# A decoder layer on eight cores: four stages woven into two, and attention's row sums and evictions moved to ScalarE

**Profiler page.** The page is one execution under the profiler, slowest core; times in us unless marked ns, Lnnn a source line. Parts: engine busy times, 40 slices in busy tenths (PEclk is TensorE's granted clock), DMA queues, the critical chain, the costliest instruction groups (busy, mean ns, idle before and its releaser), DMA issues.

```text
span 1733.2 us, 26865 instructions; the slowest of 8 cores (1711.9 to 1733.2 us)
## 1 busy us (share of the span) xinstructions
PE 1330.5 (77%) x9736; PEld 762.1 (44%) x9736; DVE 710.5 (41%) x1767; ACT 520.9 (30%) x1021; POOL 171.3 (10%) x202
## 2 busy tenths in 40 slices
PE   2787299986877766549536945489599999999998
PEld 1343145544656656414213434344255544555543
DVE  2344444423777731313134059956322222222255
ACT  4445423344666620000234333323211100111122
POOL 4000010003333300010220000000001000010000
PEclk9898599997555555569766966679799999999999
DMA  9953032001011013454750085564445130072022
GB/s 236 148 122 89 12 51 26 2 4 32 20 20 26 8 50 97 138 122 137 134 110 1 1 200 166 180 224 168 61 58 78 17 49 1 1 109 36 9 86 111
DMA packets 115984, 135.98 MB, mean 78 GB/s; under 512 B 20750, under 2 KB 96734, under 8 KB 113775
## 3 DMA queue, kind: packets, MB, share of 16 engines
q1 hardware_dynamic: 60047, 100.17, 19.5%
q0 software_dynamic: 55808, 34.10, 15.1%
HBM read 150.91 MB, written 18.58 MB: 98 GB/s over the span
## 4 chain that ended last, share of the span: by engine, by line
PE 63%; DVE 13%; DMA 11%; issue 6%; ACT 4%; POOL 1%; SPq 1%; DVEq 0%; ACTq 0%; POOLq 0%
PE ps L377 34%; PE ps L2291 9%; PE ps L378 5%; PE ps L1033 2%; DVE Kt_at L2072 2%; DMA ndel_s<-Sn_ds 2%; DMA xin_b<-x_p 2%; DMA u_d<-upad_bu 1%; PE ps L1289 1%; PE ps L761 1%; DMA S_ds<-sdel 1%; DVE msm_at L1951 1%; PE ps L438 1%; DVE Sn_ds L1752 1%; DVE msm_at L1929 1%
## 5 line engine op out<-in xcount | busy, mean ns | idle before, releaser
L377 PE MATMUL ps<-hT_m,wsl_m 128*128 128x512 bf16 (+1 forms) x840 | 175.3, 348 | 3.5 <-ACT zT_m L1238 3.5
L2282 DVE TENSOR_TENSOR aT_f<-ps,sgf_f 128x416 bf16<-128x416 f32 (+1 forms) x110 | 64.7, 589 | 260.1 <-PE ps L378 260.1
L2291 PE MATMUL ps<-wdn_f,aT_f 128*128 128x512 bf16 (+1 forms) x748 | 162.1, 379 | 3.4 <-DVE aT_f L2282 2.1
L377 PE MATMUL ps<-hT_m,wg_f 128*128 128x416 bf16 (+1 forms) x770 | 153.6, 340 | 13.5 <-DMA wu_f<-w_up 13.5
L2273 ACT ACTIVATE sgf_f<-ps 128x416 f32<-128x416 f32 (+1 forms) x110 | 56.7, 515 | 330.5 <-PE ps L378 330.5
L377 PE MATMUL ps<-hT_m,wu_f 128*128 128x416 bf16 (+1 forms) x770 | 153.6, 340 | 0.0
L2291 PEld LDWEIGHTS ps<-wdn_f,aT_f 128*128 128x128 bf16 (+1 forms) x748 | 71.7, 97 | 93.6 <-issue 8.8
L377 PEld LDWEIGHTS ps<-hT_m,wg_f 128*128 128x128 bf16 x770 | 75.5, 98 | 73.6 <-issue 15.4
L438 PE MATMUL ps<-idb_m,nxn_m 128*128 128x128 bf16 (+1 forms) x424 | 41.6, 258 | 83.6 <-DVE nxn_m L422 26.8
L377 PEld LDWEIGHTS ps<-hT_m,wsl_m 128*128 128x128 bf16 x840 | 71.4, 100 | 77.6 <-issue 14.0
L377 PEld LDWEIGHTS ps<-hT_m,wu_f 128*128 128x128 bf16 x770 | 75.7, 98 | 59.9 <-issue 1.4
(11 more groups left out here) (365 smaller groups left out, 2475.2 us busy)
## 6 DMA issues: line engine op xcount, KB each, us to landing
Kt_at<-cmk SPq DMA_DIRECT2D x32, 512.0 KB, 5.1
Vt_as<-cmv SPq DMA_DIRECT2D x16, 1024.0 KB, 8.7
Z_bu<-u_d SPq DMA_DIRECT2D x64, 135.0 KB, 3.2
xin_b<-x_p SPq DMA_DIRECT2D x16, 512.0 KB, 12.3
S_ds<-sdel SPq DMA_DIRECT2D x32, 256.0 KB, 3.1
xr_o<-x_p SPq DMA_DIRECT2D x16, 512.0 KB, 3.7
y_p<-x_x SPq DMA_DIRECT2D x16, 512.0 KB, 2.6
wdn_f<-w_down POOLq DMA_DIRECT2D x4, 1408.0 KB, 16.3
```

What stands on the lines that cost most here:

```text
L377: pe.e.matmul(out, lhsT=lhs(kc), rhs=rhs(kc), start=(kc == 0), stop=False)
L2282: dve.e.tensor_tensor(out=aT[:, f, t0:t0 + n], in0=ps[2 * (q % 3) + 1][:, 0:n], in1=sgf[q % 3][:, 0:n], op=ALU.mult).then_inc(*up("dve_f", ...
L2291: ins = pe.e.matmul(ps[6 + half][:n, :], lhsT=aT[:, k, t * 128:t * 128 + n], rhs=wdn[half][:, k, :], start=(k == 0), stop=(k == 10))
```

**Starting point.**

| | us |
|---|---|
| runs before | 1733.05 median of 3 (1732.24 to 1748.27) |
| profiled execution | 1734.78 |
| its slowest core (core 1): span | 1733.2, mean granted clock 0.813 |
| other cores: span | 1711.9 to 1730.1 |
| TensorE busy in the span | 1330.5 (77%) |
| VectorE, ScalarE, GpSimd busy | 710.5, 520.9, 171.3 |

**Computes.**

```python
def decoder_layer(x, conv_buf, sc_buf, s0, mem_k, mem_v, ...):
    y, conv_buf, sc_buf, s = parallel_mixer(rms_norm(x, norm_mix), conv_buf, sc_buf, s0, ...)
    x = x + y                                   # y = concat(conv branch c, delta branch d) @ w_out
    x = x + memory_attend(rms_norm(x, norm_mem_q), mem_k, mem_v, w_mq, w_mo)
    x = x + swiglu(rms_norm(x, norm_ffn), w_gate, w_up, w_down)

def memory_kv(mem, norm_mem_kv, w_mk, w_mv):    # prompt only; the samples bring mem_k, mem_v
    m = rms_norm(mem, norm_mem_kv)              # 256 rows
    return m @ w_mk, m @ w_mv                   # both are outputs too

def memory_attend(h, mem_k, mem_v, w_mq, w_mo): # 4 heads of 256
    s = einsum('blhd,bmhd->bhlm', h @ w_mq, mem_k) / 16
    o = einsum('bhlm,bmhd->blhd', softmax(s), mem_v)
    return o @ w_mo
# delta branch, one step per sample and head (128x128 state S):
#   S_t = exp(g) S (I - beta k k^T) + beta k v^T,   o = q^T S_t
```

**Modification.**

*ds* and *o* with the norm of *mq*, and *kv* with the queries of *mq* and the rest of *ds*, become two stages with two barriers fewer.

The first joined stage (`pe_out` and its fellows) runs over 17 row tiles: projection of tile t, transposes of the normed tile t-3 into a new tile `h2T`, and the first-pass products of state t (buffers `SA`, four). The chain of the samples' recurrence stands at step 15; the sample rows' tile follows two steps later. `wo` is loaded by GpSimd ahead of the delta stage's work, the first half of `wq` at the beginning of this stage; `xr` has four buffers.

The second joined stage (`pe_b`) runs over 56 units: 20 query groups, the 16 groups of the memory rows, 20 query groups. After every third unit comes one state of the second pass (buffers `SB`, two). Norm and transposes of the memory rows stand among the first ten units.

In attention ScalarE makes four exponentials per tile, one for each head, with the row sums in its accumulator, where VectorE had summed them; both halves of the heads' outputs are evicted by ScalarE, where VectorE had evicted one. The value tiles of *mo* are halved (`Vt`, 512 KB each instead of 1 MB, six buffers as before).

The diff, cut to its core:

```diff
     def pool_program(e):
+        pool_wo(pool)
         pool_delta(pool)
...
+    def sp_out(sp):
+        for t in range(NT + 1):
+            if t >= 4:
+                sp.wait_ge(*on("dve_o", "x1", t - 4))
+            sp.e.dma_start(out=xr[t % 4][:rows(t), :], in_=x_tile(t))...
+            if t < NS:
+                if t >= 4:
+                    sp.wait_ge(*on("pe_ds", "kq", t - 4))
+                sp.e.dma_start(out=SA[t % 4][:], in_=sdel[...])...
...
+    def pe_out(pe):
+        pe_ds0(pe)
+        pe.wait_ge(*on("wo", 1))
+        for step in range(MOS):
+            t = mo_at(step)
+            if t is not None:
+                if t >= 2:
+                    pe.wait_ge(*on("dve_o", "x1", t - 2))
+                if t == NT:
+                    pe.wait_ge(*on("dve_ds", "dT"))
+                for half in range(2):
+                    mm8(pe, ps[2 + (t % 2) * 2 + half][:n, :], ...)
+            t = mo_at(step - 3)
+            if t is not None:
+                norm_transpose(pe, J2 + t, rows(t))
+            if step < NS:
+                pe_ds1(pe, step)
+            if step == NS - 1:
+                pe_ds2(pe)
...
+    def dve_out(dve):            # in a step: residual add of tile t, mean of t-1,
+            if step == NS - 1:   # then the recurrence's chain,
+                dve_ds(dve)
+            ...                  # then scaling of t-2, eviction of t-3
...
+    UB = [("q", g) for g in range(20)]
+    for li in range(4):
+        UB.extend([("m", li * 2), ("m", li * 2 + 1)])
+        if li < 2:
+            UB.extend([("k", li * 4 + i) for i in range(4)])
+    UB.extend([("q", g) for g in range(20, 40)])
+    def ds_of(u):
+        return u // 3 if u % 3 == 2 and u // 3 < NS else None
+    def pool_b(pool):
+        for li, (wd, od, half) in enumerate(KVL):
+            if li >= 2:
+                pool.wait_ge(*on("pe_kv", "w", li - 2))
+            load3(pool, wk[li % 2][:, :, :], wd, half * 512, 512, "wk%d" % (li % 2), li)
+            if li == 1:
+                pool.wait_ge(*on("dve_n", "xn", JKV + 1))
+                load3(pool, wq[1][:, :, :], w_mq, 512, 512, "wq1", 0)
...
+    def act_b(act):
+            if kind == "q":
+                act.wait_ge(*on("pe_mq", "qa", k))
+                act.e.activation(out=qa[:, c, t0:t0 + n], in_=ps[2 + k % 2][:, 0:n], ...)
+            elif kind == "m":
+                act.wait_ge(*on("pe_kv", "mo", k))
+                if k % 4 in (1, 3):
+                    act.wait_ge(*on("st_mo", k - 1))
+                act.e.activation(out=mo_f[:, half * 512:(half + 1) * 512], ...)
...
     def act_at1(act, t):
-        for j in range(2):
-            ins = act.e.activation(out=ex[p][:, j * 512:(j + 1) * 512], in_=ps[2 * p + j][:, :], func=AF.Exp,
-                                   bias=msm[p][:, 3:4])
+        for h in range(4):
+            ins = act.e.activation(out=ex[p][:, h * 256:(h + 1) * 256],
+                                   in_=ps[2 * p + h // 2][:, (h % 2) * 256:(h % 2) * 256 + 256], func=AF.Exp,
+                                   bias=msm[p][:, 3:4], accum_out=msm[p][:, 4 + h:5 + h])
     def dve_at1(dve, t):
-        dve.e.tensor_reduce(out=m[:, 4:8], in_=ex[p][:].rearrange("p (h m) -> p h m", h=4), axis=AX.X,
-                            op=ALU.add).then_inc(*up("dve_at", "sm", t))
     def act_at3(act, t):
+        act.e.activation(out=aoT[:, 4:8, toks(t)], in_=ps[6][:, :].rearrange("p (a n) -> p a n", a=4),
                          func=AF.Copy).then_inc(*up("act_at", "o", t))
-    def dve_at3(dve, t):
-        dve.e.tensor_copy(out=aoT[:, 4:8, toks(t)], ...)
```

More of the change, by code:

```diff
@@ L1704, in act_dsample @@
[L1704 to L1710 removed]
+        for step in range(MOS):
+            t = mo_at(step)
+            if t is not None:
+                act.wait_ge(*on("dve_o", "x1", t))
+                norm_square(act, J2 + t, x1[:rows(t), t, :], rows(t))
+            t = mo_at(step - 1)
+            if t is not None:
+                norm_root(act, J2 + t, rows(t))
+            if step == NS - 1:
+                act.wait_ge(*on("pe_ds", "kq", NS - 1))
+                act.e.activation(out=kqS[:].rearrange("p s h t -> p (s h t)"), in_=ps[6][:, 0:128],
+                                 func=AF.Copy).then_inc(*up("act_ds", "kq"))
+                act.wait_ge(*on("dve_ds", "rms"))
+                act.e.activation(out=rS[:], in_=rS[:], func=AF.Sqrt).then_inc(*up("act_ds", "rms"))
+            t = mo_at(step - 3)
+            if t is not None and (J2 + t) % 2 == 0:
+                norm_evict_act(act, J2 + t, rows(t), t * 128, h2T)
@@ L1715, in dve_dsample, with dve_ds @@
                             op=ALU.mult).then_inc(*up("dve_ds", "prod"))
+        for step in range(MOS):
+            t = mo_at(step)
+            if t is not None:
+                n = rows(t)
+                dve.wait_ge(*on("xr%d" % (t % 4), t))
+                for half in range(2):
+                    hs = slice(half * 512, (half + 1) * 512)
+                    dve.wait_ge(*on("pe_o", "mm", t, half))
+                    ins = dve.e.tensor_tensor(out=x1[:n, t, hs], in0=ps[2 + (t % 2) * 2 + half][:n, :],
+                                              in1=xr[t % 4][:n, hs], op=ALU.add)
+                ins.then_inc(*up("dve_o", "x1", t))
+            t = mo_at(step - 1)
+            if t is not None:
+                norm_mean(dve, J2 + t, rows(t))
+            if step == NS - 1:
+                dve_ds(dve)
+            t = mo_at(step - 2)
+            if t is not None:
+                if t == 0:
+                    dve.wait_ge(*on("gam", 2))
+                norm_scale(dve, J2 + t, x1[:rows(t), t, :], rows(t))
+            t = mo_at(step - 3)
+            if t is not None and (J2 + t) % 2 == 1:
+                norm_evict_dve(dve, J2 + t, rows(t), t * 128, h2T)
+    def dve_ds(dve):
+        flat = lambda a: a[:].rearrange("p h s -> p (h s)")
+        kSv = kqS[:, :, :, 0].rearrange("p s h -> p h s")
+        qSv = kqS[:, :, :, 1].rearrange("p s h -> p h s")
         dve.wait_ge(*on("act_ds", "kq"))
@@ L1779, in dve_out @@
-    def dve_out(dve):
-        for t in range(NT + 1):
-            n = rows(t)
-            dve.wait_ge(*on("xr%d" % (t % 2), t))
-            for half in range(2):
-                hs = slice(half * 512, (half + 1) * 512)
-                dve.wait_ge(*on("pe_o", "mm", t, half))
-                ins = dve.e.tensor_tensor(out=x1[:n, t, hs], in0=ps[(t % 2) * 2 + half][:n, :],
-                                          in1=xr[t % 2][:n, hs], op=ALU.add)
-            ins.then_inc(*up("dve_o", "x1", t))
@@ new lines, in pe_b @@
+            if u in (8, 9):
+                norm_transpose(pe, JKV + u - 8, 128)
+            s = ds_of(u)
+            if s is not None:
+                if s == 0:
+                    pe.wait_ge(*on("act_ds", "vt"))
+                else:
+                    pe.wait_ge(*on("dve_ds", "Sn", s - 1))
+                pe.wait_ge(*on("dve_ds", "vmask", s))
+                for h in range(4):
+                    ins = pe.e.matmul(ps[7][:, HS[h]], lhsT=ktS[:, HS[h]], rhs=vmask[s % 2][:, HS[h]], start=True,
+                                      stop=True)
+                ins.then_inc(*up("pe_ds", "kv", s))
@@ L1863, in dve_kv @@
-    def dve_kv(dve):
-        norm_dve(dve, JKV, lambda i: min_[i][:, :], [128, 128], [0, 128], mem_ready, mT)
-        for li in range(2, 4):
-            half = li % 2
-            for mt in range(2):
-                k = li * 2 + mt
+            else:
+                act.wait_ge(*on("pe_kv", "kmT", k))
+                act.e.activation(out=kmT[:, k, :], in_=ps[(6, 1)[k % 2]][:, 0:256],
+                                 func=AF.Copy).then_inc(*up("act_kv", "kmT", k))
+            if u in (2, 3):
+                mem_ready(act, u - 2)
+                norm_square(act, JKV + u - 2, min_[u - 2][:, :], 128)
```

488 lines of the change are left out of this document (214 added, 274 removed), and 5 rows, old and new, of the table LOADS.

**Forecast.** Four slow stages in a row, waiting on loads and stores partly at low clock, and VectorE in attention bound the kernel. From 1734.8: -142.5 joined stages, -28.5 attention, +1.5 delta, 1.7 less for the median: 1563 us, range 1541 to 1600.

**After the run.** Run time went down by 8.7%.

| | before | changed |
|---|---|---|
| runs, us | 1732.64 median of 4 (1730.91 to 1748.27) | 1580.61 median of 4 (1577.01 to 1585.05) |
| profiled execution, us | 1734.78 | 1585.05 |
| its slowest core: span, granted clock | core 1: 1733.2, 0.813 | core 7: 1583.1, 0.861 |
| other cores: span | 1711.9 to 1730.1 | 1564.1 to 1575.7 |

The ratio is 0.9126, 95% interval 0.9111 to 0.914. In some executions of these kernels the cores of one die show a lower clock and the time is longer; the ratios, and the median of "states first" in the table further down, leave these out. The forecast was 1563: right in sign and inside the range, but the change gave 152 us and not the 170 of the sum.

A forecast was written before the change was run, and what follows sets the result against it.

The forecast's parts named there:

- First joined stage, 103.2: Output projection, norm and first state pass: memory output's 96.4 us plus 3.7 for broadcasts and 3.1 before the sample rows.
- The template: First joined stage modelled on the memory output stage, same order and loop: steps of 4.99 to 5.00 us, stage 96.4.
- the cover of the loads: First joined stage: inputs and states, 0.75 MB per 5 us or 150 GB/s, load beside the work at no cost.
- Second joined stage, 125: Queries, memory keys and values, second state pass: 109.1 us of TensorE work plus 16 of stalls and low clock.
- the sum of the stalls: Second joined stage: waits on weights, stores and first loads, plus 2.5 low clock, total 16 us, between 0 and 32.
- memory rows and first states: Second joined stage's start: these loads come in behind 4 MB of weights, costing 3 us.
- ScalarE behind a store: Second joined stage: ScalarE waits for a staging store; TensorE, two units ahead at most, loses 2 us.
- The fourth weights' wait: Second joined stage: fourth memory weights load only after the second's last use; 8.58 us before, 7 taken.
- Rival (1): Second joined stage: transfers pace it, stalls 32 instead of 16 and 4 at the start; 1583 us, chance 0.14.
- Attention, -28.5: Attention: row sums and one eviction leave VectorE, period 7.78 to 5.88 us, saving 1.90 on each of 15 tiles.
- The clock: Both joined stages: a granted clock below 0.9 in either was named as a sign that the prediction is wrong.
- The reason I feared, the small products: Both joined stages: small float32 products and waits among them keep TensorE at 1.2 GHz; 1750 us, chance 0.02.

The follow-up runs named there:

- states first: Changed kernel with the second joined stage's first two states issued ahead of memory rows and gain, first memory weights after the first memory tile: 1575.3 us, ratio 0.9089.
- staging in turn: Changed kernel with the two halves of the memory outputs' staging tile used alternately, ScalarE waiting for the store before last: 1573.0 us, ratio 0.9059.
- joined stages alone: Changed kernel with attention put back as in the kernel before, leaving only the two joined stages: 1607.3 us, ratio 0.9266.

**Where the prediction held, and why it was 18 us short.**

- **First joined stage, 103.2.** 107.9 on the profiled core (106.8 by the table's measure, 105.1 in the median). The template held: step 4.76 against 5.0, sample rows 13.5 after tile 15 as summed, broadcasts 1.86 + 1.86 for 3.7. The step that failed is the cover of the loads: I had reckoned the mean rate, 150 GB/s, and put the stage's start at nothing. There the first states came in behind the half of `wq` and the 512 KB input tiles, TensorE waited 4.2 and then worked for some microseconds at the low clock (2.86 for the group behind the second wait, 1.53 later). Three cores without that wait needed 100.9 to 101.7. So the sum without it was some 2 us too long, and it is luck that this took off a part of the miss.
- **Second joined stage, 125.** 136.8: 109.61 of work, where the sum had 111.6 with the low clock after the gaps, and 26.9 of waits, where it had 13.5. The term that failed is the sum of the stalls, in these steps:
  - I had 3 for memory rows and first states. The first late state alone cost 8.5 (4.0 to 8.5 on the eight cores), since VectorE's queue holds the next mask behind it.
  - Two more waits for a mask, 2.0 and 3.1, are in no term. They stand behind the value evictions, as shown above.
  - ScalarE behind a store, for which I had 2, is 5.0 (3.5 to 5.0); the run with the staging in turn shows that this is the store and no other.
  - The fourth weights' wait, 6.3 for 7, is right on the profiled core by luck: on the other seven it is 0 to 1.1.

  On those seven the stage took 128.9 to 133.0 by the table's measure and on this one 138.0. Rival (1), transfers that pace this stage, put it at 141. On the profiled core the rival was nearer, as it was in the time (1583 for 1580.6); on the others the forecast.
- **Attention, -28.5.** The mechanism is right: period 5.86 for 5.88, ScalarE 4.94 of at most 5.7, VectorE still without waits in the period. The size is -25.2, because the start became longer: VectorE waited 11.7 for query rows, where it was 7.86 before. The step that failed is the start, which I had left as it was.
- **Delta, +1.5.** +2.1. The first row stood beside the weights, as argued.
- **Memory output and feed-forward, 0.** +1.0 and -1.9, which no run separates from the variation between cores.
- **The clock.** I said I would be wrong if it were below 0.9 in either joined stage. It is 0.90 and 0.88, so in the second stage that sign came true. The reason I feared, the small products, isn't it: the later steps of the first stage hold the high clock (1.53 a group) with a state product in each. The low clock stands behind the gaps: after the 6.3 for weights a group took 3.15, where it takes 1.67 at the high clock.

Summed: +16.4 from the joined stages, +3.3 from attention, +0.6 from delta, -0.9 from the rest make the 19.4 by which the profiled span missed the sum. Some 6 of it are core 7's own, whose second joined stage was the longest of the eight (138.0, the median 131.8).

**What to carry to other kernels.**

Where stages are joined, sum the bytes that each join brings to one moment, not only the mean rate: here 150 GB/s on average hid a first load of 17 us. In an in-order queue, look at what stands behind each wait: here a mask behind a late state, a key eviction behind a store, a mask behind an eviction that another engine must make first. Before a load is moved out of a slow start, look whether the stage that it goes to has room: here 5.1 of the 6.9 us came back there.

**What the runs showed that I had not expected.**

- A state of 256 KB took 17.46 us beside a weight load that converts and 512 KB tiles, against 2.55 in a stage with little else to move; the store of 32 KB of queries 6.96, and 2.07 in the version in which it runs before the keys.
- The second half of 4 MB of weights, issued at the start of a stage beside input tiles, landed 33.58 us later.
- Moving 4 MB between two stages gave 6.9 us in one and took 5.1 in the other.
- The same three cores of the changed kernel (0, 3 and 4) were spared both the slow decay row and the wait for the first states; in the run of the joined stages alone these were 0, 3 and 7. No run shows why.
